# All weight remainders of the delta layer on GpSimd, none on VectorE

**Profiler page.** One profiled execution on the slowest core, in us unless ns is written; L12 is line 12 of the kernel. 1 busy time (PEld: TensorE's weight loads), 2 busy tenths in 40 slices (PEclk: granted clock), 3 DMA queues, 4 the chain that ended last, 5 costly groups with the idle time before them and its releaser, 6 DMA issues.

```text
span 1345.3 us, 23303 instructions
## 1 busy us (share of the span) xinstructions
PE 1283.9 (95%) x8701; PEld 945.6 (70%) x8701; DVE 828.2 (62%) x2324; ACT 686.7 (51%) x1789; POOL 237.1 (18%) x164
## 2 busy tenths in 40 slices
PE   5999999999999999778999999999999999989997
PEld 4866766666644445667888888888888888865643
DVE  5334445444434533795897878979788796863343
ACT  6245465464544532525657476574855748553121
POOL 7220111020001113123203031040310403100000
PEclk9999999999999999888999999999999999999999
DMA  5110001011121111101002111111111101053111
GB/s 194 32 36 28 32 32 32 17 39 57 63 94 63 48 64 62 49 32 48 33 18 78 33 48 48 33 64 33 51 46 44 65 21 64 1 213 117 48 66 76
DMA packets 19408, 74.68 MB, mean 56 GB/s; under 512 B 3040, under 2 KB 3296, under 8 KB 17760
## 3 DMA queue, kind: packets, MB, share of 16 engines
q1 hardware_dynamic: 19296, 73.18, 15.6%
HBM read 61.04 MB, written 12.12 MB: 54 GB/s over the span
## 4 chain that ended last, share of the span: by engine, by line
PE 78%; DVE 10%; ACT 8%; issue 2%; DMA 2%; POOL 0%; SPq 0%; DVEq 0%; POOLq 0%
PE bank L1761 19%; PE bank L1664 17%; PE bank L1736 8%; PE bank L1801 4%; PE bank L1691 4%; PE bank L1776 3%; PE bank L1717 3%; DVE arena L1403 3%; PE bank L1702 3%; PE bank L1853 2%; PE bank L1860 2%; PE bank L1886 2%; PE bank L1834 2%; PE bank L1835 2%; PE bank L1846 2%
## 5 line engine op out<-in xcount | busy, mean ns | idle before, releaser
L1761 PE MATMUL bank<-hn_hi,w_hi 128*128 128x512 f32 x512 | 222.9, 435 | 0.5 <-ACT arena L1044 0.5
L1761 PE MATMUL bank<-hn_hi,w_lo 128*128 128x512 f32 x512 | 202.6, 396 | 0.0
L1761 PE MATMUL bank<-hn_lo,w_hi 128*128 128x512 f32 x512 | 201.8, 394 | 0.0
L1664 PE MATMUL bank<-hn_hi,w_hi 128*128 128x512 f32 x320 | 136.8, 428 | 0.5 <-ACT arena L981 0.2
L1664 PE MATMUL bank<-hn_hi,w_lo 128*128 128x512 f32 x320 | 125.9, 393 | 0.0
L1664 PE MATMUL bank<-hn_lo,w_hi 128*128 128x512 f32 x320 | 125.6, 392 | 0.0
L1736 PE MATMUL bank<-arena 128*128 128x512 f32 x256 | 119.0, 598 | 0.0
L919 POOL TENSOR_TENSOR w_lo<-arena,w_hi 128x1024 fp32r<-128x1024 f32 x24 | 59.8, 2490 | 302.1 <-ACT w_hi L1075 302.1
L1761 PEld LDWEIGHTS bank<-hn_hi,w_lo 128*128 128x128 f32 x512 | 97.1, 190 | 22.2
L1263 DVE CUSTOM_DVE_ANT_0 arena<-bank,arena 128x384 f32<-128x384 f32 (+1 forms) x128 | 70.1, 582 | 67.1 <-issue 66.7
L1761 PEld LDWEIGHTS bank<-hn_hi,w_hi 128*128 128x128 f32 x512 | 98.0, 191 | 16.4 <-ACT arena L1044 0.7
(11 more groups left out here) (236 smaller groups left out, 2567.4 us busy)
## 6 DMA issues: line engine op xcount, KB each, us to landing
arena<-in_w SPq DMA_DIRECT2D x52, 512.0 KB, 3.4
arena<-in_x SPq DMA_DIRECT2D x16, 512.0 KB, 4.7
arena<-gc_scratch SPq DMA_DIRECT2D x8, 1024.0 KB, 4.6
x_scratch<-arena SPq DMA_DIRECT2D x8, 512.0 KB, 2.6
arena<-x_scratch SPq DMA_DIRECT2D x8, 512.0 KB, 3.7
out<-arena SPq DMA_DIRECT2D x8, 512.0 KB, 2.6
oT_scratch<-arena SPq DMA_DIRECT2D x7, 512.0 KB, 4.9
arena<-oT_scratch SPq DMA_DIRECT2D x7, 512.0 KB, 7.4
```

Of the source, the lines that this page charges most:

```text
L1664: ins = te.matmul(bank[r % 2][:], wp[:, tile % 2, k], hp[:, k, hf * HALF:(hf + 1) * HALF], start=(k == 0 and m == 0), stop=(k == KT - 1 an ...
L1761: ins = te.matmul(b[:], wp[:, t % 2, k], hp[:, k, hf * HALF:(hf + 1) * HALF], start=(k == 0 and m == 0), stop=(k == KT - 1 and m == 2))
```

**Old kernel.**

| | before |
|---|---|
| median of 3 runs | 1349.49 us (1349.24 to 1351.25) |
| profiled execution | 1347.07 us, span 1345.3 us |
| TensorE matmul busy | 1283.9 us, 95% of the span |
| VectorE busy | 828.2 us, 62% |
| ScalarE busy | 686.7 us, 51% |
| GpSimd busy | 237.1 us, 18% |

**Task.**

```python
def deltanet_mixer(hn, w_in, conv_w, a_log, dt_bias, out_norm, w_out):
    proj = hn @ w_in                      # 8 heads x (k, q, v, gate) tiles of 128 columns
    qkv = silu(short_conv_centred(proj[..., :n_qkv], conv_w))
    ...                                   # l2 norm of q and k, beta, decay g
    o = gated_delta_chunked(forward) + flip(gated_delta_chunked(backward))
    o = rms_norm_per_head(o) * out_norm * silu(gate)
    return o @ w_out
```

**Patch.** Every fourth weight tile from tile 8 on (six tiles) had its remainder computed by VectorE, at the event `wrest` in the last stage of the scan. Now GpSimd computes it, at the tile's `ws` event, as it does for the other tiles.

```diff
-                        19: sub[17:20], 20: sub[20:22], 21: sub[22:24], 22: sub[24:] + spread(h) + [("wrest", 4 * h + 4)] * (h < B_HEADS - 1)}
+                        19: sub[17:20], 20: sub[20:22], 21: sub[22:24], 22: sub[24:] + spread(h)}
...
-        def by_dve(t):
-
-            return t % 4 == 0 and t >= 8
...
                 if e[0] == "ws":
                     t = e[1]
-                    if by_dve(t):
-                        continue
                     pool.wait_ge(w_rounded, t + 1)
                     pool.wait_ge(w_split, t)
                     gp.tensor_tensor(w_lo[:, t % 2], ring1[:, t % 2], w_hi[:, t % 2].bitcast(F32), ALU.subtract).then_inc(w_split, 1)
...
-                elif e[0] == "wrest":
-                    t = e[1]
-                    dve.wait_ge(w_rounded, t + 1)
-                    dve.wait_ge(w_split, t)
-                    ve.tensor_tensor(w_lo[:, t % 2], ring1[:, t % 2], w_hi[:, t % 2].bitcast(F32), ALU.subtract).then_inc(w_split, 1)
```

**Effect.** The changed kernel takes 1359.48 us (1357.67 to 1361.23, six runs) where the kernel before takes 1349.83 us in its six runs: 9.65 us more. So the loss is 8.7 to 9.7 us. The profiled execution took 1360.28 us with a span of 1358.5 us.

The account below looks back on a forecast made before the run. TensorE was taken to bound the delta layer's scans, busy 541.00 of 550 us. Nothing counted for VectorE's 7.1 us; stalls of 6 x 1.3 = 8 us, perhaps less with overlap, gave 1356.5 us, range 1350 to 1361.

Parts of the forecast that it names:

- What is taken off VectorE is worth nothing: Delta layer's scans: removing six VectorE subtractions, 6 x 1.18 = 7.1 us, shortens no TensorE wait and counts for nothing.
- GpSimd starts as soon as the tile is rounded: Last third of the scan: idle GpSimd starts at about 673.6 us, ten microseconds before VectorE did, and runs 2.37 us.
- VectorE is held until GpSimd ends: First of twelve small SBUF-to-SBUF operations before the state update waits for GpSimd's end, delaying that update some 2.2 us.
- The hold costs TensorE what exceeds the slack: At the scan matmul needing the state, TensorE stalls about 1.3 us per head, 8 us over six, perhaps less with overlap.
- The way to the other side: Small operations pass between GpSimd's accesses, stall under about 0.9 us slack, VectorE reaches inversion sooner: about 1347.5 us; faster: 0.06.

**Why the prediction was right.**

The main cause of the outcome is that GpSimd's subtraction, at its new hour, holds VectorE until it ends: the state update (the VectorE operation whose result TensorE's next scan matmuls read) comes 2.18 us later in each of six heads, and TensorE stands still for 1.46 us of that, 6 x 1.46 = 8.8 us in all. The forecast was 1356.5 us, 1350 to 1361, and slower; measured were 1359.48 us against 1349.83.

**What is taken off VectorE is worth nothing.** The prediction counted nothing for the 6 x 1.18 = 7.1 us that VectorE no longer spends, because TensorE had no idle time around the place where VectorE had done the work. Right: with the six subtractions done by neither engine the kernel took 1350.83 us, a ratio of 0.9997 (0.9988 to 1.0006) to the kernel before, which took 1350.75 us in the 27 runs beside this and the runs told below.

**GpSimd starts as soon as the tile is rounded.** Right: it started 0.08 us after ScalarE's rounding ended, where VectorE had begun the same subtraction about ten microseconds after it.

**VectorE is held until GpSimd ends.** Right, and to one instruction: a product of 60 elements on each partition, both inputs in SBUF, took 2.40 us in place of 0.21 while GpSimd ran 2.40 us, and the small operations behind it kept their usual 0.17 to 0.22 us. Six such holds are the 13.0 us by which that group of products grew. The Trainium skill, "SBUF — State Buffer", section "Who interferes with whom", says that a VectorE instruction with two SBUF inputs contends with a GpSimd instruction that reads SBUF, and that the later one waits for the whole of the other; the 2.40 us here agree.

**The hold costs TensorE what exceeds the slack.** Right in kind, a little small. The slack is the delay of the state update that TensorE does not feel, because it has other matmuls to do meanwhile. The prediction had a delay of 2.2 us, a slack of about 0.9, a stall of 1.3 a head and 8 us in all, and its forecast stood 7 us above before, since the operations might overlap. The delay is 2.18 us. The time from the matmul ahead of the scan's matmul to that matmul grew from 0.23 to 1.69 us (679.18 to 680.87), a loss of 1.46 us, so the slack was 0.72: the scan's matmul starts 0.50 us behind the start of the state update (680.37 to 680.87), where the prediction took 0.3. (The wait of 1.29 us that the trace gives counts from the recorded end of the matmul before, which overlaps its successor.) Six times 1.46 is 8.8 us, and no overlap took anything off it.

In the two traces the stretch that holds the six heads grew by 9.52 us, 0.8 more than that. The rest is small and can be read: behind each stall the second scan matmul starts 0.29 us after the first in place of 0.22 (680.87 to 681.16, against 677.78 to 678.00), 0.4 us over six heads; and a seventh stall at the state update, present before as well, grew by 0.36 us. That seventh one is not shown to belong to the change: with VectorE's subtractions kept and GpSimd's added, it was as short as before, and the loss came all the same.

With GpSimd's operation cut to half its columns the delay was 1.08 us and the loss 0.34 a head, which is the same slack again, and the kernel took 1352.92 us, 2.2 us more than before and not half of the full loss.

**It is the hour, not the engine.** With the same six subtractions on GpSimd, made to wait for VectorE's last step in the scan, the kernel took 1350.47 us (ratio 0.9991, 0.9978 to 1.0004). With VectorE's subtractions kept and GpSimd doing the same work at the early hour besides, it took 1358.9 us (1.0053, 1.0038 to 1.0067), and TensorE's wait for the state update was 8.1 us, as good as the 8.5 us of the changed kernel against 0.4 before. That rules out the earlier transfer of the next weight tile into the freed buffer and VectorE's shorter program as needed for the loss; and where neither engine did the work that transfer was early too, without a loss.

**The way to the other side did not come.** It had the small operations pass between GpSimd's accesses and a gain of about 2 us. They did not pass; and the run in which nobody does the work shows that even without any hold there was no gain to have.

**What to carry to other kernels.**

Before work goes from VectorE to GpSimd, ask at what moment GpSimd will start it and which of VectorE's operations run then with all inputs in SBUF. To the first of them add what is left of GpSimd's operation, subtract the slack of whoever waits behind, and count the rest once per loop. Idle GpSimd time is not free by itself: of the two hours tried here, the one in the middle of VectorE's small operations cost 8.7 to 9.7 us, and the one where VectorE worked from PSUM, with no TensorE wait behind it, cost nothing measurable. One extra wait that moved the start was worth that whole difference. An engine's busy time that rises after work was taken from it can be the sign of such a hold: look for the group whose mean grew at an unchanged shape.

**What the runs showed of the hardware.**

In the six holds GpSimd had started first. It lost almost nothing (2.40 us for its usual 2.37), while VectorE's first operation on SBUF alone took GpSimd's full 2.40 us and those behind it nothing extra. An addition of VectorE with one input in PSUM ran in 0.69 us in the middle of the same GpSimd operation, as it does alone (mean 688 ns in the kernel before).

The hold also goes the other way, where VectorE has started first. Elsewhere in the kernel after:

```profile
896.18 1.81 DVE L1397 SCALAR_TENSOR_TENSOR arena<-arena,cw 128x1024 f32<-128x1024 f32 x1
...
896.86 3.37 POOL L913 TENSOR_TENSOR w_lo<-arena,w_hi 128x1024 fp32r<-128x1024 f32 x1
...
898.02 2.24 DVE L1451 TENSOR_SCALAR arena<-arena 128x8 f32<-128x8 f32 x1
```

GpSimd's subtraction, issued while VectorE's operation ran to 897.99 us, took 3.37 us in place of 2.37. VectorE's next operation then took 2.24 us, to GpSimd's end at 900.23, where the same one took 0.17 us in the kernel before (L1462): one input in SBUF was enough here to be held.
